# A transformer layer on eight cores: context block moved forward, finer waits, quartered reciprocals, six output tiles inside attention

## What was changed

- The order of blocks in the front is latent 0, 1, 2, context, latent 3. The scores of a unit wait for the keys that they need (latents 0 to 2 and context at iteration 0, latent 3 at iteration 6), and the values likewise.
- Scaling of the token tiles is shared by GpSimd (even) and VectorE (odd), in buffers of their own. The first projections wait for each chunk of scaled weights; the shift chunk of the modulation stands after two of the u projections on TensorE. Token tiles 4 to 7 are sent later in the list, beside that chunk.
- The reciprocal of 64x512 is made in four parts of 64x128, one after each of four iterations.
- Six output tiles instead of four are projected inside attention, every 16 iterations from 184. VectorE copies them out of PSUM and makes both sums of squares (before: ScalarE).
- After attention, y6 and y7 come first; the load of the down projection is issued in four parts.
- `prow` has 128 rows, zeros below the first, for a matmul that had one row; the rotary key is projected with 128 columns instead of 64.

```diff
-Y_AT = {t: 186 + 12 * t for t in range(4)}
+Y_AT = {t: 184 + 16 * t for t in range(6)}
...
-    q = [("T", 0), ("T", 1), ("y", 4), ("T", 2), ("T", 3), ("y", 5), ("F", 0), ("X", 4), ("y", 6), ("F", 1), ("X", 5), ("T", 4), ("y", 7),
-         ("F", 2), ("X", 6), ("T", 5), ("F", 3), ("F", 4), ("X", 7), ("T", 6), ("F", 5), ("T", 7), ("F", 6)]
+    q = [("y", 6), ("y", 7), ("T", 0), ("T", 1), ("T", 2), ("T", 3), ("S", 4), ("S", 5), ("X", 6), ("S", 6), ("F", 0), ("T", 4), ("X", 7), ("S", 7),
+         ("F", 1), ("T", 5), ("F", 2), ("T", 6), ("y", 8), ("F", 3), ("T", 7), ("F", 4)]
...
-            if t == 16:
-                q.append(("W", 0))
+            if t in (16, 18, 20, 22):
+                q.append(("W", (t - 16) // 2))
...
+CTX = 3
+LAT = {0: 0, 1: 1, 2: 2, 4: 3}
+TILE0 = [0, 4, 8, 12, 14, 18]
...
+def front_pe():
+
+    ev = [x for x in FRONT if x[0] != "C"]
+    at = ev.index(("u", 0, 1)) + 1
+    return ev[:at] + [("C", 0)] + ev[at:]
...
+                if key == ("q", 0, 0):
+                    e.wait_ge(v_wp, kc + 1)
+                m = e.matmul(pb(b, t), lhsT=w[:, kc, c0:c0 + 128], rhs=xT[g % 2][:, kc, 0:t], start=kc == 0, stop=kc == 7)
...
         def scores(i):
+            if i == 0:
+                e.wait_ge(a_t, 9)
+                e.wait_ge(v_t, 9)
+                e.wait_ge(a_bk, 16)
+                e.wait_ge(v_bk, 16)
+                e.wait_ge(l_kr, 64)
+            if i == 1:
+                e.wait_ge(v_qn, 8)
+            if i == 6:
+                e.wait_ge(a_bk, 20)
+                e.wait_ge(v_bk, 20)
+                e.wait_ge(l_kr, 80)
+            if i % 72 == 0:
+                e.wait_ge(a_bq, 4 * (tq + 1))
+                e.wait_ge(v_bq, 4 * (tq + 1))
+                e.wait_ge(l_rq, 64 * (tq + 1))
...
-            for t, at in Y_AT.items():
-                if i == at + 9:
-                    ynorm(t)
-                if i == at + 13:
-                    xnorm(t)
...
+        def inverse(u, part):
+
+            sl = slice(part * 128, (part + 1) * 128)
+            if part == 0:
+                e.wait_ge(p_pv, 9 * (u + 1))
+                if u:
+                    e.wait_ge(v_cat, u)
+            e.reciprocal(out=denS[0:64, sl], in_=psum[64:128, 4 + u % 2, sl]).then_inc(v_den, 1)
...
-            e.reciprocal(out=denS[0:64, :], in_=pb(4 + u % 2, 512, 64, 128)).then_inc(v_den, 1)
...
         def y_after(i):
             for t, at in Y_AT.items():
-                if i == at + 9:
+                if i == at + 8:
+                    ykeep(t)
+                    ysquare(t)
+                if i == at + 10:
                     yscale(t)
                 if i == at + 14:
+                    xsquare(t)
+                if i == at + 16 and t < 4:
                     xscale(t)
...
-            if i % 9 == 8:
-                u = i // 9
+            if i >= 8 and (i - 8) % 9 < 4:
+                inverse((i - 8) // 9, (i - 8) % 9)
...
-                e.dma_start(out=wd0[:], in_=wdv[:, 0:16, :]).then_inc(l_wdn, 16)
-                e.dma_start(out=wd1[:], in_=wdv[:, 16:22, :]).then_inc(l_wdn, 16)
+                if n < 3:
+                    f0, f1 = ((0, 6), (6, 12), (12, 16))[n]
+                    e.dma_start(out=wd0[:, f0:f1, :], in_=wdv[:, f0:f1, :]).then_inc(l_wdn, 16)
+                else:
+                    e.dma_start(out=wd1[:], in_=wdv[:, 16:22, :]).then_inc(l_wdn, 16)
```

More of the change, by code:

```diff
@@ L46, in sequence @@
 def sequence():
-    q = [("T", 0), ("T", 1), ("y", 4), ("T", 2), ("T", 3), ("y", 5), ("F", 0), ("X", 4), ("y", 6), ("F", 1), ("X", 5), ("T", 4), ("y", 7),
-         ("F", 2), ("X", 6), ("T", 5), ("F", 3), ("F", 4), ("X", 7), ("T", 6), ("F", 5), ("T", 7), ("F", 6)]
+    q = [("y", 6), ("y", 7), ("T", 0), ("T", 1), ("T", 2), ("T", 3), ("S", 4), ("S", 5), ("X", 6), ("S", 6), ("F", 0), ("T", 4), ("X", 7), ("S", 7),
+         ("F", 1), ("T", 5), ("F", 2), ("T", 6), ("y", 8), ("F", 3), ("T", 7), ("F", 4)]
     last = {k: max(n for n, x in enumerate(SETS) if x[0] == k) for k in range(12)}
-    t = 8
-    for n in range(7, 44):
+    t = 9
+    for n in range(5, 44):
         q.append(("F", n))
@@ L74, with block_of @@
 SEQ = sequence()
-def front():
[L81 to L85, removed]
+CTX = 3
+LAT = {0: 0, 1: 1, 2: 2, 4: 3}
+TILE0 = [0, 4, 8, 12, 14, 18]
+VEVEN = [0, 2, 4, 6, 7]
+def block_of(i):
+    return max(p for p in range(5) if TILE0[p] <= i)
@@ new lines, in front, with queries, keys @@
+def front():
+    def queries(p):
+        return [("br", p, gr, v) for gr in range(2) for v in range(2)] + [("bq", p, pr) for pr in range(4)]
+    def keys(p):
+        return [("bk", p, pr) for pr in range(4)] + [("bv", p, j) for j in range(TILE0[p + 1] - TILE0[p])]
+    ev = [("X", 0), ("X", 1), ("R", 0), ("S", 0), ("X", 2), ("X", 3), ("R", 1), ("S", 1)] + [("t", i) for i in range(4)] + [("A", 0)]
+    ev += [("q", 0, 0), ("q", 0, 1), ("kv", 0), ("C", 0), ("u", 0, 0), ("u", 0, 1), ("kr", 0), ("nq", 0), ("u", 0, 2), ("Nq", 0), ("nk", 0),
+           ("u", 0, 3), ("Nk", 0), ("W", 0), ("X", 4), ("X", 5), ("R", 2)]
+    b = queries(0)
+    ev += b[:2] + [("S", 2)] + b[2:4] + [("X", 6), ("X", 7), ("R", 3)] + b[4:5] + [("t", 4)] + b[5:6] + [("S", 3), ("t", 5)] + b[6:]
+    ev += [("X", 8), ("X", 9), ("R", 4), ("t", 6), ("t", 7)]
+    todo = keys(0)
+    for p in (1, 2):
+        nt = TILE0[p + 1]
+        for b, main in enumerate([("q", p, 0), ("q", p, 1), ("kv", p), ("kr", p), ("u", p, 0), ("u", p, 1), ("u", p, 2), ("u", p, 3)]):
@@ L86, in front @@
             ev.append(main)
-            if b == 2 and g == 0:
-                ev.append(("C", 0))
+            if b == 0:
+                ev += [("S", nt // 2), ("X", nt + 2)]
+            if b == 1:
+                ev += [("X", nt + 3), ("R", nt // 2 + 1)]
             if b == 3:
-                ev.append(("nq", g))
+                ev += [("nq", p), ("S", nt // 2 + 1)]
             if b == 4:
-                ev += [("Nq", g), ("nk", g)]
+                ev += [("Nq", p), ("nk", p)]
             if b == 5:
-                ev.append(("Nk", g))
-                todo += [("br", g, gr, v) for gr in range(2) for v in range(2)] + [("bq", g, pr) for pr in range(4)]
-                todo += [("bk", g, pr) for pr in range(4)] + [("bv", g, j) for j in range(4)]
@@ L97, in front @@
[L97 to L104, removed]
+                ev.append(("Nk", p))
+            if 2 <= b <= 5 and nt + b - 2 < TILE0[p + 2]:
+                ev.append(("t", nt + b - 2))
@@ L105, in front @@
+            if b == 6:
+                ev.append(("X", nt + 4))
+            if b == 7:
+                ev += [("X", nt + 5), ("R", nt // 2 + 2)]
+            if b == 5:
+                ev += todo
+                todo = queries(p) + keys(p)
+            else:
                 ev += todo[:2]
                 todo = todo[2:]
[L107 to L110, removed]
@@ L111, in front @@
-    ev += [("bk", 4, pr) for pr in range(4)] + [("bv", 4, j) for j in range(2)]
+    ev += [("kv", 3), ("S", 8)] + todo[:2] + [("t", 14), ("kr", 3)] + todo[2:4] + [("t", 15), ("nk", 3)] + todo[4:6] + [("t", 16)] + todo[6:8]
+    ev += [("Nk", 3), ("t", 17)] + todo[8:]
+    todo = keys(3)
+    ev += [("q", 4, 0)] + todo[:2] + [("q", 4, 1)] + todo[2:4] + [("kv", 4)] + todo[4:] + [("kr", 4), ("nq", 4), ("u", 4, 0), ("Nq", 4), ("nk", 4)]
+    todo = keys(4) + queries(4)
+    ev += [("u", 4, 1), ("Nk", 4), ("u", 4, 2)] + todo[:2] + [("u", 4, 3)] + todo[2:]
@@ L112, in front @@
     return ev
 FRONT = front()
-FILLS = [e for e in FRONT if e[0] in ("A", "C", "kr", "u", "nq", "nk", "br", "bq", "bk", "bv")]
+def front_pe():
+    ev = [x for x in FRONT if x[0] != "C"]
+    at = ev.index(("u", 0, 1)) + 1
+    return ev[:at] + [("C", 0)] + ev[at:]
+FRONT_PE = front_pe()
+FILLS = [e for e in FRONT_PE if e[0] in ("A", "C", "kr", "u", "nq", "nk", "br", "bq", "bk", "bv")]
 def build():
@@ L167, in build @@
     xst = [T("xst%d" % i, [128, 1024], F32, R3 + i * 4 * KB) for i in range(5)]
-    xs = [T("xs%d" % i, [128, 1024], BF16, R3 + i * 4 * KB) for i in range(5)]
+    xse = [T("xse%d" % i, [128, 1024], BF16, R3 + i * 4 * KB) for i in range(5)]
+    xso = [T("xso%d" % i, [128, 1024], BF16, R2 + (24 + 2 * i) * KB) for i in range(4)]
+    xs13 = [T("xs13_%d" % i, [128, 1024], BF16, R0 + (32 + 2 * i) * KB) for i in range(2)]
     rq1 = T("rq1", [128, 512], F32, R3 + 20 * KB)
@@ L266, in build @@
         if g:
-            before["q", g, 0], before["q", g, 1], before["kv", g] = ("q", g - 1, 0), ("q", g - 1, 1), ("kv", g - 1)
+            before["kv", g] = ("kv", g - 1)
+    for g, old in ((1, 0), (2, 1), (4, 2)):
+        before["q", g, 0], before["q", g, 1] = ("q", old, 0), ("q", old, 1)
     def k_of(h, kt):
@@ L282, in ybank, with xs, xdst @@
     def ybank(t):
-        return 6 if t < 4 else (t % 2) * 2
+        return 6 if t < 6 else (t % 2) * 2
     def ntok(g):
-        return 512 if g < 4 else C
+        return C if g == CTX else 512
+    def xs(i):
```

(106 more changed lines are left out.)

235 lines of the change are left out of this document (109 added, 126 removed).

## The computation

```python
mod = silu(c) @ w_ada + b_ada            # shift, scale, gate, twice; the same from c_ctx
h_lat = modulate(rms_norm(x, g_pre_mix), sh_m, sc_m)
u_f, q_a, kv_a, kr_raw = split(h_lat @ w_in)            # 512, 256, 128, 32
kv_a_c, kr_c = split(modulate(rms_norm(ctx, g_pre_mix), csh_m, csc_m) @ w_in[:, 768:])
kn, v = mla_keys_values(kv_a, ...)        # 8 heads, 64 + 64; context likewise
qn, qr = mla_queries(q_a, ...)            # 8 heads, 64 + 32 (rotary)
attn = softmax((qn.kn + qr.kr) * scale) @ v             # over latent and context keys
four = einsum(fft2(u_f by group).real, w_fourier)
y = concat(four, attn) @ w_out
x = x + gt_m * rms_norm(y, g_post_mix)
h2 = modulate(rms_norm(x, g_pre_ffn), sh_f, sc_f)
out = x + gt_f * rms_norm((silu(h2 @ w_gate) * (h2 @ w_up)) @ w_down, g_post_ffn)
```

## The kernel as it stood

| | |
|---|---|
| time, median of 3 runs | 1056.88 us (1055.07 to 1084.12) |
| profiled execution | 1055.95 us |
| its span, slowest core | 1054.4 us (cores 1044.4 to 1054.4) |
| TensorE busy | 934.2 us (89%) |
| ScalarE busy | 495.8 us (47%) |
| VectorE busy | 385.0 us (37%) |
| GpSimd busy | 224.6 us (21%) |
| share of the chain that ended last | TensorE 76%, DMA 8%, VectorE 7%, issue 4%, ScalarE 2% |
| mean granted TensorE clock, eight cores | 0.967 to 0.975 |

### Its profile

The page is one execution under the profiler, slowest core; times in us unless marked ns, Lnnn a source line. Parts: engine busy times, 40 slices in busy tenths (PEclk is TensorE's granted clock), DMA queues, the critical chain, the costliest instruction groups (busy, mean ns, idle before and its releaser), DMA issues.

```text
span 1054.4 us, 14387 instructions; the slowest of 8 cores (1044.4 to 1054.4 us)
## 1 busy us (share of the span) xinstructions
PE 934.2 (89%) x4608; PEld 417.5 (40%) x4695; DVE 385.0 (37%) x460; ACT 495.8 (47%) x687; POOL 224.6 (21%) x210
## 2 busy tenths in 40 slices
PE   1379986998899898789799999995999999999997
PEld 0244432434344433333344444442444444444443
DVE  0146676856565654344433333211101211211012
ACT  3147755987799788789652334210111111111111
POOL 7086630000000001210051444100233100000232
PEclk9979996998999999999999999997999999999999
DMA  9974229980200520210261692999633155530232
GB/s 177 199 205 120 61 46 173 158 147 3 80 1 3 79 81 21 70 52 1 35 166 41 132 208 81 167 167 126 120 120 108 53 80 80 80 41 1 81 110 90
DMA packets 53974, 99.12 MB, mean 94 GB/s; under 512 B 3328, under 2 KB 31488, under 8 KB 53776
## 3 DMA queue, kind: packets, MB, share of 16 engines
q0 software_dynamic: 36720, 46.47, 30.1%
q1 hardware_dynamic: 17184, 51.73, 15.1%
HBM read 125.58 MB, written 16.78 MB: 135 GB/s over the span
## 4 chain that ended last, share of the span: by engine, by line
PE 76%; DMA 8%; DVE 7%; issue 4%; ACT 2%; POOL 1%; another core or an unknown queue 1%; SPq 0%; DVEq 0%; POOLq 0%; ACTq 0%
PE ps L667 14%; PE ps L654 13%; PE ps L649 13%; PE ps L473 11%; PE ps L604 10%; PE ps L388 5%; PE ps L626 4%; DMA wst<-w_up 3%; DMA win<-w_in 3%; DVE denS L974 3%; PE ps L512 1%; ACT PT L778 1%; DMA KTc<-krs 1%; PE ps L587 1%
## 5 line engine op out<-in xcount | busy, mean ns | idle before, releaser
L778 ACT ACTIVATE PT<-ps 128x1024 bf16<-128x1024 f32 x288 | 287.8, 1023 | 49.0 <-PE ps L473 38.6
L649 PE MATMUL ps<-h2T,wst 128*128 128x512 bf16 x690 | 166.6, 382 | 13.1 <-DMA wst<-w_up 11.3
L473 PE MATMUL ps<-QT,KT 96*128 96x512 bf16 x512 | 157.8, 390 | 21.6 <-ACT PT L778 13.0
L604 PE MATMUL ps<-PT,Vt 128*128 128x512 bf16 x550 | 170.3, 387 | 3.0 <-DVE catT L976 1.3
L654 PE MATMUL ps<-h2T,wst 128*128 128x512 bf16 x692 | 166.4, 381 | 2.0 <-DVE act L1072 1.3
L801 ACT ACTIVATE sg<-ps 128x512 f32<-128x512 f32 x88 | 52.6, 597 | 226.8 <-PE ps L649 226.8
L667 PE MATMUL ps<-wd,act 128*128 128x512 bf16 x690 | 151.5, 379 | 2.9 <-DVE act L1072 2.2
L974 DVE RECIPROCAL denS<-ps 64x512 f32<-64x512 f32 x32 | 107.5, 3359 | 91.1 <-PE ps L604 90.9
L1072 DVE TENSOR_TENSOR act<-sg,ps 128x512 bf16<-128x512 f32 x88 | 60.4, 687 | 213.6 <-PE ps L654 213.3
L649 PEld LDWEIGHTS ps<-h2T,wst 128*128 128x128 bf16 x704 | 68.9, 98 | 95.7 <-issue 15.0
L654 PEld LDWEIGHTS ps<-h2T,wst 128*128 128x128 bf16 x704 | 69.1, 98 | 85.7 <-issue 3.9
(11 more groups left out here) (154 smaller groups left out, 725.2 us busy)
## 6 DMA issues: line engine op xcount, KB each, us to landing
wst<-w_gate POOLq DMA_DIRECT2D x10, 1024.0 KB, 12.8
wst<-w_up POOLq DMA_DIRECT2D x10, 1024.0 KB, 17.9
xst<-x SPq DMA_DIRECT2D x16, 512.0 KB, 7.5
wring<-w_ada POOLq DMA_DIRECT2D x4, 2048.0 KB, 19.2
p7x<-x SPq DMA_DIRECT2D x16, 512.0 KB, 5.2
x1s<-p7x SPq DMA_DIRECT2D x16, 512.0 KB, 2.9
p7x<-x1s SPq DMA_DIRECT2D x16, 512.0 KB, 4.1
out<-p7x SPq DMA_DIRECT2D x15, 512.0 KB, 2.8
```

Of the source, the lines that this page charges most:

```text
L473: m = e.matmul(pb(sb + j), lhsT=k_of(h, kt), rhs=QTl[tq][0:96, h, :], start=True, stop=True)
L604: m = e.matmul(pb(4 + u % 2), lhsT=Vt[:, kt, h, :], rhs=PT[i % 3][:, j * 512:(j + 1) * 512], start=kt == 0, stop=kt == 17)
L649: m = e.matmul(pb(6), lhsT=wst[k % 2][0][:, kc, fi * 128:(fi + 1) * 128], rhs=h2T[:, kc, tok:tok + 512], start=kc == 0, stop=kc == 7)
L778: e.activation(out=PT[i % 3][:], in_=pb2((i % 2) * 2), func=AF.Exp).then_inc(a_exp, 1)
```

## Measured

The edit saved 1.2% of the run time.

| | before | after |
|---|---|---|
| time, median | 1056.88 us (3 runs, 1055.07 to 1058.14; a fourth took 1084.12) | 1044.43 us (4 runs, 1042.82 to 1045.46) |
| ratio | | 0.9883, 95% interval 0.9859 to 0.9906 |
| span of the profiled execution | 1054.4 us | 1042.9 us |

What follows compares the result with a forecast made beforehand. TensorE, busy 89% of the span, sets the end; its idle time can be won. Terms 14 + 8 + 8 + 7 + 3.5 were given as 40 us, 38 kept: 1019 us, range 1005 to 1036.

Steps and rivals of the forecast that it cites:

- 14 for the up weights: Late gate/up: down-projection load cut in four over twelve chunks, so up weights arrive in time; 11.3 us wait, some 3 restart.
- 8 at the start of attention: TensorE busy 13.26 of 22 us; earlier context and waits per key pair free first scores from the last blocks: 8 us.
- 8 inside it: Attention: norms off ScalarE and reciprocal in quarters win 8 of the 13.0 us TensorE waits for the exponential.
- 7 for two output tiles: Two more output tiles, 3.45 us each, fit where TensorE is busy 65.78 of 80 us: 7 us off the tail.
- 3.5 in the front: Front: two u projections run before the shift chunk, whose weights TensorE waited 8.4 us for: 3.5 us.
- four more passes of VectorE per tile: VectorE takes over four passes of 1024 columns per tile, so 38 of the 40 us are kept.
- the slow restart: After the up-weights wait, eight matmuls take 3.57 us where sixteen take 3.45 at full pace: some 3 us lost.
- nothing behind attention: Tiles 6 and 7 cover the last quotient's wait, but transposes 2 and 3 have nothing before their evictions: counted zero.
- The rival of the forecast: VectorE's passes stall attention some 3 us for each of six tiles, front gains nothing: 1040 us; within 2% 0.09, slower 0.02.

Runs made afterwards that it cites:

- the mended kernel: Changed kernel with tiles 4 to 7 early, the weight loads early and block 0's order as before: 1015.93 us, ratio 0.9611.

## Looking back

### Why the prediction was right in direction and wrong in size

The main cause of the measured outcome: the change gained about 40 us in attention and behind it (22 and 18), 16 of them were lost again in attention to one late weight load, and the front itself, which was forecast to shrink, grew by 12.4 us. With the two modulation loads that stand first in GpSimd's closing list issued 30 and 10 us earlier, the time fell from 1044.4 to 1030.4 us. With the norms, scaling and transposes of token tiles 4 to 7 moved ahead again it fell to 1024.7 us. With the scaling of the query weights and block 0's queries also nearly in their old order it fell to 1015.9 us. That is 41 us under the kernel before, with the rest of the change in place.

The forecast was 1019 us, in the range of 1005 to 1036, and faster by over 2%; the kernel measured 1044.4 us and is 1.2% faster. The forecast had five terms: 14 for the up weights, 8 at the start of attention, 8 inside it, 7 for two output tiles and 3.5 in the front, which add up to 40.5 us (it wrote 40). Against the stages of the span:

- **Front and start of attention, 3.5 and 8 us: this step failed.** The prediction read the idle time at the border between front and attention (TensorE busy 13.26 of 22 us) as time that finer waits would free, and counted two u projections moved ahead of the shift chunk as gained. Measured: the front is 12.4 us longer, 24 us on the wrong side of the forecast. The prediction looked at what the moved items leave and not at what they now stand behind. ScalarE makes the norms of tiles 4 to 7 at 74 to 79 us, behind block 0's evictions, where before it made them at 46 to 58 us while it waited for the bias anyway; VectorE scales the query weights at 75.4 us instead of 66.7. Block 1 then starts at 91.5 us instead of 75.6. Its last wait, 4.6 us, is for an eviction on ScalarE, made at 90.1 us, which stands behind the norm of a tile that was loaded only at 88.2 us. Putting tiles 4 to 7 back moved the first exponential by 3.7 us. With that and the early loads it came at 179.1 us, and block 0's old order moved it by 9.9 more, to 169.2 us against 169.4 before the change. So even with the front mended nothing of the 11.5 us appears. No gain of the two u projections is seen either: the shift weights arrive when they did (57.8 us against 57.2), and the projection behind the two early ones waits 2.5 to 2.9 us for an eviction that needs the bias.
- **The border with attention, 8 of these 11.5 us.** The wait of 5.3 us for the context copy went, but the queries of latent 3 and their rotary sums now close the front: from the start of block 1 to the first scores it takes 90.6 us in the mended kernel and 92.7 us before, 2 us where 8 were forecast.
- **The late load, 16 us within attention, 14.5 of the time: the sum had no term for it.** In GpSimd's list the modulation loads stood behind the last rotary sums, and these moved from 151 to 179 us with latent 3. Three loads of 2048 KB left 28 us later, the load of the gate weights queued behind them, and TensorE waited 13.7 us for it. Attention itself started 12 us later, which hid a part. The Trainium skill, page "TensorE: Matmul & The Clock Gate", section "Architectural detail: the array is 16× 32×32, not 1× 128×128", says that ScalarE and VectorE are strictly first in, first out, and that GpSimd is so in each of its Q7 cores. The trace agrees: the load whose own condition (all 18 transposes done) held near 149 us was issued at 180.8 us.
- **Inside attention, 8 us: right in direction, too small, and covered by that loss.** Attention went from 345.6 to 339.6 us with two more output tiles in it. Without the late load it takes 323.4 us, so 22 us were gained and 16 given back. Of the gain, 11 us belong to the quartered reciprocals: with whole ones attention took 334.6 us, and the time rose by 11 us. The mechanism was the forecast one, small copies let in between. The size is larger than the waits: idle time of TensorE was 6.2 us of it, and 5.0 us were the same matmuls run at a lower mean clock. The other 11 us are not shown apart: the wait for the exponential fell from 13.0 to 0.5 us, but the norms left ScalarE and the output tiles came to stand 16 iterations apart in the same change, and no run separates these two. The forecast took off some 2 us for four more passes of VectorE per tile; the code has three, of 1.2 us each, and no wait of TensorE for them appears (VectorE is busy 55 of 80 us there, TensorE 79).
- **Up weights, 14 us: right mechanism, too large.** With the down-projection load back in one place the time rose by 7.5 us, and the wait was 6.2 us instead of 11.3. Of the 3 us that the forecast added for the slow restart, its own rows show 1.8 (3.57 us against 1.73 for eight matmuls).
- **Two output tiles, 7 us off the tail, and nothing behind attention.** The whole stretch from the last exponential to the first down projection shrank by 18.0 us, where 14 + 7 = 21 were forecast. Behind attention it lost: gate/up chunk 0 starts 20.5 us after the last exponential instead of 17.7, and between and behind the transposes TensorE waits 6.7 and 2.4 us, against 4.6 before for the last quotient. The forecast had named such a stall and put it at nothing. The longer wait has a cause that it did not name: half of the evictions (into `h2T`) are VectorE's, and they stand behind a product (`p7t`) that waits 4.0 us for a norm factor:

```profile
534.84 1.28 DVE L1097 SCALAR_TENSOR_TENSOR p7t<-ps,rstd,G 128x1024 f32<-128x1024 f32 x1 [4.04 <-POOL rstd L1280]
536.04 1.36 DVE L1181 TENSOR_SCALAR h2T<-ps,Acol,modc 128x256 bf16<-128x256 bf16 x4
```

The rival of the forecast, that VectorE's passes stall attention, did not happen. That its time of 1040 us was nearly met is luck: the causes were others.

### What to carry to other kernels

When a block of work changes places in lists that several engines walk in order, follow each engine's own list, not only the one that sets the end: what does the moved item now stand behind, and which transfers are issued behind it? A weight load belongs at the point where its buffer comes free, not at the end of a list of compute; here that alone was 14.5 us. And an idle stretch at a border between stages is not a gain until it is clear that the work moved into it does not itself become the new last step.

### What the runs showed of the hardware

- Short waits cost more than their length. In the changed kernel TensorE was busy 2.85 of 5.8 us in several short pieces, the last wait being 1.44 us for a transposed tile. The next eight matmuls took 3.50 us, where eight take 1.73 at full pace, so they ran at the lower of the two levels, 1.2 GHz instead of 2.4, and the granted clock of that stretch is 0.53. In the kernel with tiles 4 to 7 early the same wait of 1.44 us was followed by 3.57 and 2.85 us for eight each. In the stretch from 57 to 91 us, with TensorE busy 19.57 of 34.4, the mean granted clock is 0.70. The idle time that quartered reciprocals removed from attention is 6.2 us, and removing it was worth 11. The two stretches of the changed kernel (busy time of TensorE, its weight loads, VectorE, ScalarE and GpSimd, then granted clock, DMA share and GB/s):

```profile
147.00:152.80 5.80, 2.85 (x22) 1.24 (x20) 3.88 (x8) 4.38 (x7) 0.00 (x0) 0.99 0.18 48
152.80:156.30 3.50, 3.48 (x10) 1.29 (x11) 0.97 (x2) 0.00 (x0) 0.00 (x0) 0.53 0.00 0
```

- In the wait for the gate weights the transfers ran at 164 GB/s with all DMA engines occupied (share 1.07), eight cores at once, for weights that are read in 32 bits and stored in 16. The Trainium skill, page "DMA: Bandwidth & Descriptors", section "Bandwidth", gives 341 GB/s for a transfer of 1 MB issued by GpSimd on one core alone. The trace has less than half of that, but it counts a load of 1024x1024 weights as 2048 KB, so as what is stored. What is read is twice as much, 328 GB/s by an estimate from these two numbers. No run here has one core alone or a load without the conversion, so which part is due to the other cores and which to the conversion stays open.
- A reciprocal of 64x128 takes 0.92 us as an instruction, but four in a row take 3.39 us, which is the 3.37 us of one with 64x512. Over the whole kernel the quarters make VectorE's reciprocals 111.7 us instead of 107.5.
- GpSimd's scaling of a token tile, 128x1024 from 32 to 16 bits, took 2.85 us before and has a median of 1.12 us after (1.11 to 2.04). The change also gave it a second operation, a multiplication by 1.0, and let VectorE scale every other tile; no run tells which of the two made it faster.
